# A hybrid decoder layer on eight cores: the projection for the convolution in another order of channel blocks, four input buffers, and the sample rows in the middle of the v tiles

**Trace summary.** The page is one execution under the profiler, slowest core; times in us unless marked ns, Lnnn a source line. Parts: engine busy times, 40 slices in busy tenths (PEclk is TensorE's granted clock), DMA queues, the critical chain, the costliest instruction groups (busy, mean ns, idle before and its releaser), DMA issues.

```text
span 1131.7 us, 18583 instructions; the slowest of 8 cores (1120.4 to 1131.7 us)
## 1 busy us (share of the span) xinstructions
PE 943.0 (83%) x6589; PEld 494.0 (44%) x6696; DVE 568.3 (50%) x968; ACT 533.1 (47%) x876; POOL 149.6 (13%) x177
## 2 busy tenths in 40 slices
PE   2798997978888788988776998899996879687997
PEld 1344453455444344444442443455553344343443
DVE  3589986055565354544577676235532523242332
ACT  3477774364554666665675521555551122213211
POOL 5000010011001000000000124010112023223210
PEclk9889998988999689997886999899998789897999
DMA  9922107249211010303010104954378868878731
GB/s 179 192 62 59 65 6 89 30 76 134 36 19 20 0 20 1 39 1 38 1 19 1 39 19 64 133 81 70 57 113 161 174 168 205 204 176 195 208 120 65
DMA packets 99671, 94.52 MB, mean 84 GB/s; under 512 B 6002, under 2 KB 80018, under 8 KB 99580
## 3 DMA queue, kind: packets, MB, share of 16 engines
q0 software_dynamic: 52928, 43.10, 28.6%
q1 hardware_dynamic: 46652, 50.22, 14.9%
HBM read 116.16 MB, written 20.24 MB: 121 GB/s over the span
## 4 chain that ended last, share of the span: by engine, by line
PE 55%; DVE 11%; DMA 11%; ACT 10%; issue 10%; SPq 1%; POOL 1%; DVEq 0%; ACTq 0%; POOLq 0%
PE pp L710 23%; PE pp L1080 11%; PE pp L978 5%; DVE mix L1278 3%; DMA hn<-w_out 3%; DMA o_ssm_s<-ar 3%; DMA ar<-st_ssm 2%; PE pp L837 2%; DMA mix<-x_p 2%; PE pp L833 2%; ACT ar L1937 1%; ACT ar L1885 1%; PE pp L1004 1%; PE pp L849 1%; PE pp L911 1%
## 5 line engine op out<-in xcount | busy, mean ns | idle before, releaser
L710 PE MATMUL pp<-hn,ring 128*128 128x512 bf16 (+1 forms) x1710 | 356.4, 360 | 16.5 <-ACT mix L1810 7.8
L710 PEld LDWEIGHTS pp<-hn,ring 128*128 128x128 bf16 x1760 | 154.8, 101 | 188.6 <-issue 40.9
L1278 DVE SCALAR_TENSOR_TENSOR mix<-pp,ar,mix 128x509 f32<-128x509 f32 (+1 forms) x144 | 97.4, 737 | 21.8 <-ACT mix L1754 21.4
L1080 PE MATMUL pp<-hn,mix 128*128 128x512 bf16 (+1 forms) x413 | 96.1, 381 | 0.4
L1611 DVE TENSOR_TENSOR ar<-pp,ar 128x512 f32<-128x512 f32 (+1 forms) x34 | 23.2, 690 | 140.3 <-PE pp L1080 137.4
L561 POOL TENSOR_TENSOR ar<-ar 128x1 f32<-128x1 f32 (+1 forms) x53 | 39.8, 751 | 389.3 <-DVE ar L1618 151.3
L1080 PE MATMUL pp<-ring,mix 128*128 128x512 bf16 (+1 forms) x281 | 76.6, 420 | 1.9 <-issue 1.0
L554 POOL DMA_DIRECT2D ring<-w_in x27 | 24.5, 910 | 325.5 <-PE pp L710 248.8
L2067 ACT CAST ar<-ar 128x512 bf16<-128x512 f32 x32 | 19.6, 618 | 99.7 <-DMA ar<-st_ssm 99.7
L1080 PEld LDWEIGHTS pp<-hn,mix 128*128 128x128 bf16 (+1 forms) x420 | 41.8, 100 | 50.8 <-issue 2.9
L978 PE MATMUL pp<-ring,hn 128*128 128x512 bf16 (+1 forms) x272 | 60.0, 380 | 0.5 <-ACT mix L1959 0.5
(11 more groups left out here) (300 smaller groups left out, 1611.7 us busy)
## 6 DMA issues: line engine op xcount, KB each, us to landing
ring<-w_in POOLq DMA_DIRECT2D x27, 512.0 KB, 9.4
mix<-x_p SPq DMA_DIRECT2D x16, 512.0 KB, 6.6
ar<-ck POOLq DMA_DIRECT2D x16, 512.0 KB, 5.9
ar<-x_p SPq DMA_DIRECT2D x16, 512.0 KB, 7.2
ar<-cv POOLq DMA_DIRECT2D x16, 512.0 KB, 8.2
ar<-st_ssm SPq DMA_DIRECT2D x32, 256.0 KB, 6.5
y_p<-ar SPq DMA_DIRECT2D x16, 512.0 KB, 4.6
o_ssm_s<-ar SPq DMA_DIRECT2D x32, 256.0 KB, 5.2
```

The source lines that it names most:

```text
L710: ins = e.matmul(bank(b)[:, 0:n], w[:, k, (c % 2) * 128:(c % 2) * 128 + 128], hnT[:, k, lo:lo + n], start=k == 0, stop=k == 7)
L1080: ins = e.matmul(bank(b)[:L], mixT[:, k, i * 128:i * 128 + L], wout(k)[:, half * 512:(half + 1) * 512], start=k == 0, stop=k == 23)
L1278: e.scalar_tensor_tensor(to, row[:, 0:509 + kk] if q == 0 else row[:, kk:kk + 509], cwc[:, c, 1 + kk:2 + kk], to, ALU.mult, ALU.add).then_ ...
```

**Starting point.**

| | us |
|---|---|
| median of three runs | 1140.61 (1133.45 to 1142.29) |
| the profiled execution: its own time | 1133.25 |
| its span on the slowest core | 1131.7 (all cores 1120.4 to 1131.7) |
| TensorE busy | 943.0 (83%) |
| VectorE busy | 568.3 (50%) |
| ScalarE busy | 533.1 (47%) |
| GpSimd busy | 149.6 (13%) |
| mean granted TensorE clock of the cores | 0.916 to 0.925 |

**Task.**

```python
D_MODEL = 1024; BATCH = 8; SEQ = 2048; DEC_BATCH = 128; DEC_SEQ = 4
SPLIT_SIZES = (2 * GM_WIDTH, GM_WIDTH, SSM_WIDTH, CONV_DIM, SSM_HEADS, MEM_WIDTH, MEM_WIDTH)   # CONV_DIM = 1536

def hybrid_layer(x, conv_state, ssm_state, mem_k, mem_v, ...):
    hn = rmsnorm(x, norm_g)
    proj = jnp.einsum('btd,de->bte', hn, w_in)
    gm_uv, gm_gate, ssm_z, ssm_xbc, ssm_dt, mem_q, mem_gate = jnp.split(proj, SPLIT_POINTS, axis=-1)
    a_out, v_rows = gmlp_branch(gm_uv, gm_norm_g, gm_norm_b, gm_w_spatial, gm_b_spatial)
    a_out = a_out * jax.nn.silu(gm_gate)
    b_out, ssm_new, conv_new = mamba2_branch(ssm_z, ssm_xbc, ssm_dt, conv_state, ssm_state, ...)
    c_out = memory_branch(mem_q, mem_gate, mem_k, mem_v)
    mixed = jnp.concatenate([a_out, b_out, c_out], axis=-1)
    y = x + jnp.einsum('bte,ed->btd', mixed, w_out)
    return y, ssm_new, conv_new, v_rows

def gmlp_branch(uv, ...):
    uv = jax.nn.gelu(uv, approximate=False)
    u, v = jnp.split(uv, 2, axis=-1)
    v = layernorm(v, gm_norm_g, gm_norm_b)      # v of the sample rows is an output of its own (gmlp_v_sample)
    ...

def causal_conv(xbc, conv_state, conv_w, conv_b):   # depthwise, width 4, over 1536 channels, then silu
    ...
```

**Patch.** The 48 units of the first phase are taken in the order of a list: channel blocks 0 to 7 of quarter 0, then of quarter 1, then blocks 8 to 11 of quarters 0 and 1, then quarters 2 and 3 whole. Tables say at which unit a tile of x is squared and scaled, at which it is turned, and where the z units and the dt rows stand: one at a time between the xbc units. `begin` now stands ahead of the squares in ScalarE's program, the first four tiles are scaled without waiting for the mean of the next one, x has four buffers, and tiles 3 to 6 are issued ahead of the constants, with the weight blocks issued later and one by one. Three small pieces of work after the first phase stand three or four z units later. In the v phase the sample rows are the thirteenth tile instead of the last, and the waits that guard the reused buffers name the last or the fourteenth tile to fit.

```diff
@@ -173,7 +173,7 @@
     C0 = 16 * 1056
-    xt = [mixf[:, C0 + i * 1024:C0 + (i + 1) * 1024] for i in range(3)]
+    xt = [mixf[:, C0 + i * 1024:C0 + (i + 1) * 1024] for i in range(3)] + [view(common, 1024)]
     xsb = [mix[:, (C0 + 3072 + i * 512) * 2:(C0 + 3072 + i * 512) * 2 + 1024] for i in range(2)]
@@ -265,7 +265,7 @@
         if kind == "v":
-            return P.at("v", 16, n // 2)
+            return P.at("v", 15, n // 2)
         if kind == "xbc":
@@ -299,6 +299,21 @@
         return (0, 512) if q == 0 else (509 * q + 3, 509) if q < 4 else (2039, 9)
+
+
+    UNITS = [(c, q) for lo, hi in ((0, 8), (8, 12)) for q in range(2) for c in range(lo, hi)] + [(c, q) for q in (2, 3) for c in range(12)]
+
+    MEAN_AT = {t: t - 4 if t < 8 else 12 * (t // 4 - 1) + (0, 2, 4, 5)[t % 4] for t in range(4, 19)}
+    TURN_AT = {t: MEAN_AT[t] + 3 for t in range(4, 19)}
+
+    Z_AT = {18: (0, 0), 20: (1, 0), 22: (0, 1), 24: (1, 1), 31: (0, 2), 34: (1, 2), 41: (0, 3), 44: (1, 3)}
+    DT_AT = {(20, 24, 32, 40)[t // 4] + t % 4: t for t in range(16)}
+
+    def tiles_at(table, u):
+        return [t for t in sorted(table) if table[t] == u]
+
+
+    V_TILES = list(range(12)) + [16] + list(range(12, 16))
     def width(i):
@@ -413,9 +428,9 @@
             src = x_p[t * 128:(t + 1) * 128, :] if t < 16 else x_s if t == 16 else mem[(t - 17) * 128:(t - 16) * 128, :]
-            if t >= 3:
-                sp.wait_ge(*D.at("norm", t - 3, "scaled"))
-            e.dma_start(out=xt[t % 3][:width(t), :], in_=src).then_inc(*H.mark("x%d" % (t % 3), t))
+            if t >= 4:
+                sp.wait_ge(*D.at("norm", t - 4, "scaled"))
+            e.dma_start(out=xt[t % 4][:width(t), :], in_=src).then_inc(*H.mark("x%d" % (t % 4), t))
         rows(0)
@@ -423,7 +438,8 @@
             e.dma_start(out=dst, in_=src).then_inc(*H.mark("filter"))
-        rows(3)
+        for t in range(3, 7):
+            rows(t)
         for dst, src in ((hv[:, 0:16], dt_bias.partition_broadcast(128)), (hv[:, 16:32], a_log.partition_broadcast(128)),
@@ -431,7 +447,7 @@
             e.dma_start(out=dst, in_=src).then_inc(*H.mark("consts"))
-        for t in range(4, 19):
+        for t in range(7, 19):
             rows(t)
@@ -463,7 +479,7 @@
         sp.wait_ge(*D.at("v", 16, "gv"))
-        e.dma_start(out=o_gv, in_=vg[16 % 5][0:64, :]).then_inc(*O.mark("gv"))
+        e.dma_start(out=o_gv, in_=vg[V_TILES.index(16) % 5][0:64, :]).then_inc(*O.mark("gv"))
         def residual_rows(i):
@@ -564,14 +580,13 @@
             root("norm", t, 4 * (t % 3))
-            if t == 1:
-                load("xbc", 2)
-                load("xbc", 3)
+            if t in (1, 2):
+                load("xbc", t + 1)
+            if t in (5, 6):
+                load("xbc", t - 1)
+            if t == 7:
+                load("z", 0)
                 consts()
-            if t == 3:
-                load("xbc", 4)
-                load("xbc", 5)
-                load("z", 0)
                 load("z", 1)
@@ -591,9 +606,9 @@
             e.dma_start(out=Kb[s % 2], in_=ck[s].rearrange("(m p) e -> p m e", p=128)).then_inc(*W.mark("K%d" % (s % 2), s))
-        for i in range(17):
-            root("v", i, 32 + 4 * (i % 4))
-            if i == 11:
+        for k, i in enumerate(V_TILES):
+            root("v", i, 32 + 4 * (k % 4))
+            if k == 11:
                 load_keys(0)
@@ -725,17 +740,16 @@
                 filter_columns()
-        for q in range(4):
-            for c in range(12):
-                project("xbc", c, q, SEVEN)
-                if c in (5, 7, 9, 11) and 4 * q + 4 + (c - 5) // 2 <= 18:
-                    rows_to_columns(4 * q + 4 + (c - 5) // 2)
-                if (c, q) == (8, 0):
-                    other_columns()
-            for c in range(2):
-                project("z", c, q, SEVEN)
-            for t in range(4 * q, 4 * q + 4):
-                dt_rows(t)
+        for u, (c, q) in enumerate(UNITS):
+            project("xbc", c, q, SEVEN)
+            for t in tiles_at(TURN_AT, u):
+                rows_to_columns(t)
+            if u == 8:
+                other_columns()
+            if u in Z_AT:
+                project("z", *Z_AT[u], SEVEN)
+            if u in DT_AT:
+                dt_rows(DT_AT[u])
         dt_rows(16)
@@ -780,11 +794,11 @@
                 project("z", c, q, SEVEN)
-                if (c, q) == (2, 1):
+                if (c, q) == (2, 4):
                     cumulated()
-                if (c, q) == (3, 0):
+                if (c, q) == (3, 3):
                     split_rows()
-                if (c, q) == (3, 2):
+                if (c, q) == (4, 1):
                     conv_tails()
@@ -968,19 +982,19 @@
                     ins.then_inc(*P.mark("gsetup", "bias", half))
-        for i in range(17):
+        for k, i in enumerate(V_TILES):
             L = width(i)
...
                 pe.wait_ge(*loaded("v", 2 * half + 1))
-                for k in range(8):
-                    ins = e.matmul(bank(b)[:L], hnT[:, k, i * 128:i * 128 + L], wpair("v", half, k), start=k == 0, stop=k == 7)
+                for kk in range(8):
+                    ins = e.matmul(bank(b)[:L], hnT[:, kk, i * 128:i * 128 + L], wpair("v", half, kk), start=kk == 0, stop=kk == 7)
                 ins.then_inc(*P.mark("v", i, half))
-            if i == 0:
+            if k == 0:
                 mean_squares(1, 3)
-            if i in (3, 5, 7):
-                gmlp_setup((i - 3) // 2)
+            if k in (3, 5, 7):
+                gmlp_setup((k - 3) // 2)
         def mixed(j, q):
...
@@ -1278,33 +1292,29 @@
             return D.last()
-        mean(0)
         for t in range(4):
-            if t < 3:
-                mean(t + 1)
+            mean(t)
             norm(t)
...
         older = None
-        for q in range(4):
-            for c in range(12):
-                u = q * 12 + c
-                dv.wait_ge(*D.at("setup", "cw"))
-                dv.wait_ge(*A.at("conv", c, q, "begun"))
-                two = tap(c, q, u, 2, "step")
-                if older:
-                    dv.wait_ge(*older[3])
-                    tap(*older[0:3], 0, "conv", older[0], older[1], "acc")
-                dv.wait_ge(*two)
-                older = (c, q, u, tap(c, q, u, 1, "step"))
-                if c in (0, 2, 4, 6) and 4 * q + 4 + c // 2 <= 18:
-                    mean(4 * q + 4 + c // 2)
-                if c in (1, 3, 5, 7) and 4 * q + 4 + c // 2 <= 18:
-                    norm(4 * q + 4 + c // 2)
-                if (c, q) == (8, 0):
-                    other_columns()
-                if (c, q) == (8, 1):
-                    skips()
+        for u, (c, q) in enumerate(UNITS):
+            dv.wait_ge(*D.at("setup", "cw"))
+            dv.wait_ge(*A.at("conv", c, q, "begun"))
+            two = tap(c, q, u, 2, "step")
+            if older:
+                dv.wait_ge(*older[3])
+                tap(*older[0:3], 0, "conv", older[0], older[1], "acc")
+            dv.wait_ge(*two)
+            older = (c, q, u, tap(c, q, u, 1, "step"))
+            for t in tiles_at(MEAN_AT, u - 1):
+                norm(t)
+            for t in tiles_at(MEAN_AT, u):
+                mean(t)
+            if u == 8:
+                other_columns()
+            if u == 20:
+                skips()
         dv.wait_ge(*older[3])
@@ -1520,19 +1530,21 @@
                     e.tensor_copy(biasj[:, half * 4:half * 4 + 4, :], bank(ps.of("bias", half)).rearrange("p (h t) -> p h t", h=4)).then_inc(*D.mark("gsetup", "bias", half))
-        def layer_norm(i):
+        def layer_norm(k):
+            i = V_TILES[k]
             L = width(i)
-            v = vg[i % 5][:L, :]
+            v = vg[k % 5][:L, :]
             dv.wait_ge(*A.at("v", i, 1))
             dv.wait_ge(*D.last())
-            moments(v, L, 1024, 32 + 4 * (i % 4), "step")
-            c = 32 + 4 * (i % 4)
+            moments(v, L, 1024, 32 + 4 * (k % 4), "step")
+            c = 32 + 4 * (k % 4)
             e.tensor_scalar(st[:L, c + 1:c + 2], st[:L, c + 1:c + 2], EPS, None, ALU.add).then_inc(*D.mark("v", i, "var"))
-        def layer_scale(i):
+        def layer_scale(k):
+            i = V_TILES[k]
             L = width(i)
-            v = vg[i % 5][:L, :]
-            c = 32 + 4 * (i % 4)
+            v = vg[k % 5][:L, :]
+            c = 32 + 4 * (k % 4)
             dv.wait_ge(*G.at("v", i))
...
@@ -1745,16 +1757,16 @@
         def begin(c, q):
-            u = q * 12 + c
+            u = UNITS.index((c, q))
             b = ps.of("xbc", c, q)
...
             if u >= 5:
-                ac.wait_ge(*A.at("conv", (u - 5) % 12, (u - 5) // 12, "act"))
+                ac.wait_ge(*A.at("conv", *UNITS[u - 5], "act"))
             ac.wait_ge(*D.at("setup", "cw"))
...
         def convolved(c, q):
-            u = q * 12 + c
+            u = UNITS.index((c, q))
             lo, n = given(q)
@@ -1809,7 +1821,7 @@
             elif kind == "u":
-                ac.wait_ge(*D.at("v", 16, "gv"))
```

(63 more changed lines are left out.)

**After the run.** The edit saved 1.5% of the run time.

| | before | after |
|---|---|---|
| median of the timed runs, us | 1139.86 (1133.45 to 1142.29, 4 runs) | 1121.35 (1120.26 to 1125.58, 4 runs) |
| the profiled execution: span of the slowest core | 1131.7 | 1118.7 |
| spans of the eight cores | 1120.4 to 1131.7 | 1098.9 to 1118.7 |
| mean granted TensorE clock of the cores | 0.916 to 0.925 | 0.923 to 0.936 |

The ratio of after to before is 0.9853, with a 95% interval of 0.9805 to 0.9901: faster by 1.5% (the two medians of the table alone would give 0.984, inside this interval). Executions slowed clearly by a lower granted clock on cores of one die are left out of every comparison, which leaves two of four of the run with a key block moved (the others took 1196.5 and 1213.6 us), while with the v order alone two cores of one die were at 0.895 to 0.91 even in those that are left.

The account below looks back on a forecast made before the run. The prediction took VectorE to bound the first phase from 80 us on. It summed 11 us there and 8 us at the v to u seam to 19, less 1 for clock: 1140.6 - 18, about 1122 us, range 1108 to 1134.

Parts of the forecast that it names:

- VectorE bounds the first phase, and its taps start 12 us earlier: First phase: VectorE is full from 80 us; with `begin` first and earlier loads, taps start near 28 us, about 12 us earlier.
- Tile 7 behind the constants costs some 5 us: First phase, fourth unit: tile 7 still queues behind the constants, so in-order ScalarE may wait some 5 us for it.
- the strongest way to a slower kernel: Late weight blocks and tile 7 hold up the taps, the clock falls, time ends near 1146 us; chance of slower 0.05.
- VectorE's idleness around z and dt vanishes, worth 4 us: First phase, 60 to 80 us: spreading z and dt mostly removes VectorE's 5.5 us of idleness, counted as 4 us.
- The first phase nets 11 us, and the phases behind it wait for its results: First phase: 12 - 5 + 4, about 11 us net; later phases wait for its results and move along.
- The seam between v and u gives 8 us: Between v and u: sample rows as thirteenth tile overlap the store ScalarE waits 14.5 us for; counted as 8 us.
- 1 us less for a lower granted clock: Whole kernel: a fuller TensorE is granted less clock (0.89 between 60 and 80 us), costing perhaps 1 us.

**Why the prediction came out right, and where its steps were wrong.**

The main cause of the gain is the first part of the change: the new first phase and three small pieces of work behind it that stand later. With the new first phase and the moved pieces, and the v order left as it was, the kernel took 0.9905 (0.9865 to 0.9945) of the time of before, and a core's median span fell from 1126.0 to 1114.2 us. About 6 us of this hang on the moved pieces (a median span of 1117.3 us with the pieces in their old places, 1111.2 us with them moved). The v order (the sample rows as the thirteenth of the v tiles) wins 9 us at its seam and gives most of it back to a late load, which leaves 1 to 5 us where the output projection starts. The forecast of 1122 us met 1121.35 us, but its terms did not come out one by one.

- "VectorE bounds the first phase, and its taps start 12 us earlier." The start was right: 10.4 us earlier, at 27.9 instead of 38.3 us. The bound was not. The last tap came at 160.9 us instead of 162.4, so 8.9 of the 10.4 us were gone (5.6 to 8.9 in three executions of this first phase). Two things took them. TensorE is as full as VectorE once VectorE starts early: between 90 and 100 us it was busy 10.00 of 10 us and VectorE 8.81. With the eight z units taken out from between the taps the last tap came 8.5 us earlier, and the third phase no earlier at all (218.6 against 217.2 us). And TensorE stands still for weights: on the three cores that waited 1.5 to 4.0 us for them the third phase began at 212.4 to 214.4 us, some 12 us before the 225.8 us of the kernel before, on the five that waited 8.1 to 12.7 us at 215.4 to 220.5 us. That is a comparison of cores, not an experiment, but a second execution of the same first phase, in a kernel that differs by one later load alone, splits in the same way: 211 to 213 us on the three cores with the least waiting, 218 to 222 us on the three with the most. A third, with the v order undone, splits less clearly.
- "Tile 7 behind the constants costs some 5 us." The wait was there, 4.5 us on the profiled core, but it was not what ended last. TensorE waited longer for the second to fourth weight block, 1.5 to 12.7 us in all, and before the change not at all. I named late weight blocks as the strongest way to a slower kernel and left them out of the sum. What makes them late is in part settled: the second block, issued at the same 3.2 us, landed at 29.3 to 31.8 us instead of 20.2 to 26.0 us, so a later issue is not the reason. By then SyncE had issued seven tiles of x (by 18.4 us), where before it had issued four by 14.4 us and the next from 22.7 us on; no run gives the tiles their old times, so it is likely that they are the reason, and not shown.
- "VectorE's idleness around z and dt vanishes, worth 4 us." It vanished between 60 and 80 us (19.70 of 20 us busy on the profiled core instead of 14.50) and came back later, when the z units stood among the taps.
- "The first phase nets 11 us, and the phases behind it wait for its results." At the start of the third phase it was 8.6 us, and that start does not hang on the last tap, which came 56 us earlier, but on what TensorE has done by then. Most of it came from what the sum did not hold: the three small pieces that now stand three or four z units later. With them back in their old places the third phase began at 222.8 us, only 3.0 us earlier than in the kernel before; TensorE waited 5.9 us for VectorE's sums (2.7 us with the pieces moved) and had a granted clock of 0.66 instead of 0.84 between 170 and 180 us, the way to the third phase grew from 56.3 to 62.9 us, and the ratio to the kernel before went from 0.9853 to 0.9935. The diff showed these moves and the trace of before showed the wait that they remove (4.3 us of TensorE for VectorE); both were passed over.
- "The seam between v and u gives 8 us." It gave 9.0 us: the step from the last v tile to the first sample scores fell from 18.9 to 9.9 us, and the 10.3 us wait of TensorE to 1.7 us. What the step missed is what TensorE meets when it comes 9 us earlier. The idle time had covered a load: the third key block was issued behind four weight blocks and landed 16.4 to 20.4 us later before the change, 13.4 to 19.9 us later after it, and now TensorE was there first. It waited up to 6.4 us, with a low clock around the end of the wait (0.77 of full speed from 709 to 724 us on the profiled core), and the stretch with the sample scores grew from 136.9 to 143.4 us. With this one load issued ahead of three of the four blocks the stretch took 135.8 us. This is shown from both sides, by the edit that removes the wait and by the v order alone, which brings it (1.7 to 8.2 us on every core).
- "1 us less for a lower granted clock." The clock did not fall; it was 0.923 to 0.936 on the cores instead of 0.916 to 0.925. The 0.89 that the step took for the price of a full TensorE was none: split up, the same stretch of the kernel before has 0.55 from 60 to 65 us, just behind pauses of TensorE of 2.4 and 1.1 us, and 1.00 from 65 to 80 us, where TensorE is busy 14.89 of 15 us.

The sum of what the stages show up to the output projection is 8.8 + 9.0 - 6.5 = 11.3 us (the lead at the end of the v tiles, the seam, and what the stretch with the sample scores takes back), where the prediction had 19. The stretch behind it was 5.8 us shorter in the changed kernel, though no line of it was changed. In the other runs, with the same code there, that stretch took 259.5 to 265.5 us against 267.0 before, so one execution of each says little about it; what shortens it stays open. That the total still came to the predicted time is in part luck: a gain too large by some 8 us was met by one that nobody had counted, and within the first part the moved pieces made up for much of what the reordered phase fell short.

**What to carry to other kernels.**

When an engine's start is pulled forward, ask which engine would be full afterwards and add up that one's work, and ask whether its first loads come earlier too; the start of the old bottleneck is not the gain. An idle gap on the critical engine also hides the loads issued around it: before closing the gap, list the loads that are due just behind it and their place in the queue, because a block that stands fifth in line is late as soon as the engine is punctual. And count the small moves of a diff: three pieces of work shifted by a few units were worth at least as much at the start of the third phase (5.6 us) as the reordered phase ahead of them (3.0 us).

**What the runs showed of the hardware.**

- A wait of a few microseconds of TensorE came with a lower clock behind it: in the stretch of 10 us in which TensorE's wait of 5.9 us ended the granted clock was 0.66, with a shorter wait at the same place in the changed kernel (2.7 us) it was 0.84. At full clock TensorE runs at 2.4 GHz, so part of these stretches ran at the lower level of 1.2 GHz.
- Key blocks of 512 KB, issued by GpSimd, had a median time to landing of 5.9 us on the profiled core. The one in fifth place, behind four weight blocks, needed 20 us there (the DMA engines were busy for 98% of 689 to 714 us), and 7.6 to 11.4 us on the eight cores when it stood second.
- A weight block issued by GpSimd at 3.2 us landed 17.0 to 22.8 us later before the change and 26.1 to 28.6 us later after it. What differs among the loads by then is what SyncE issued: seven tiles of x by 18.4 us instead of four. That this is the cause was not isolated.
- In one run two cores of one die ran the whole v phase at a granted clock near 0.81 while TensorE was busy 10.00 of 10 us, and took 80.3 us for what a core at 1.00 did in 66.2 us. Nothing in the program differs between them.
